# Second block: keys first from the scaled input, the norm in the scores, values last with the output product in quarters

## The chip, the cores and the metric

The kernel runs on all 8 cores of one Trainium2 chip (two dies of four cores). Each core gets the whole input and computes 32 of the 256 tokens of the output. The metric is the device time of the slowest core, in microseconds (us). Most of the program is one static order of instructions on each of five engines: TensorE (PE in the profile), VectorE (DVE), ScalarE (ACT), GpSimd (POOL) and SyncE (SP), which issues most loads. Semaphores tie the engines together.

## The reference

Two blocks follow each other on 256 tokens of width 1024, all in float32. The change touches the front of the second, here cut to what matters:

```python
h = rmsnorm(x, norm1_g[l]) * (1.0 + sc1) + sh1
proj = h @ w_in[l]                       # queries, keys, values of 16 heads
...
s = jnp.einsum('bhqd,bhqkd->bhqk', qb, kg) * scale + bb
s = jnp.where(mb, s, -jnp.inf)
...                                       # softmax, times the values
y = jnp.concatenate([rmsnorm(merge(o_na), out_norm_na_g[l]),
                     rmsnorm(merge(o_dil), out_norm_dil_g[l])], axis=-1) @ w_out[l]
x = x + g1 * y
h2 = rmsnorm(x, norm2_g[l]) * (1.0 + sc2) + sh2
x = x + g2 * peer(h2, ...)                # router, top 16 of 16384 experts, gathered rows
```

Here x is already normed by the first block's last norm, so a token's input to `w_in` is x times a per-feature gain `s1` times one number per token, r, plus a per-feature shift `sh1`. Because r is one number per token, it can be applied behind the weight product, if the shift's own product is carried beside it.

## The kernel before

Activations lie with the features on the 128 partitions and the tokens along the free axis. A weight product works on tiles of 128 output features: a chunk of 1024 x 128 weights (512 KB, one load) comes into one of four places of a ring (`raw`); ScalarE copies its rounded high part (`WH`, `hi`, L526), VectorE or GpSimd subtracts for the low part (`WL`, `lo`, L857 and L1521), and TensorE does eight times three matmuls (high by high, high by low, low by high) into one PSUM bank. A ring place is free for the next `hi` once the tile four chunks earlier is done (`place_free`), and SyncE loads it anew once the low part is made (`load`). The order is written out by hand on every engine.

The first block ends with its output product (`out_part`), after which VectorE and ScalarE make the scaled input x times s1 in two parts, `XGH` and `XGL` (`gained_high` L720, `gained_low` L1205), with two more columns for the shift. The second block then runs on TensorE in this order:

- eight value tiles (`v2_tile`, L1947) from the scaled input, since the norm of the tokens can be applied later; behind the second, `spread` (L1698) adds the squared inputs, which GpSimd has summed (L1616), over the partitions; behind the fifth, `turn_row` turns the norm r to one number per partition, for the value copies (`v_token`, ScalarE L747);
- meanwhile VectorE makes r (L1231 and `newton`) and then the normed, shifted input in two parts into `X1H` and `X1L` (`modulated`, L1239 and L1244, with ScalarE L736), from which come the own tokens' input `hq`;
- eight key tiles (`keys_of`, L2006) from `X1H` and `X1L`. Between them stand the queries of the 32 own tokens (`queries`, L1984), their turn (`queries_turn`), the scores of heads 0 to 7 (`mix_scores`, L2032), the turn of the probabilities (`mix_turn`, L2041) and the value product (`mix_values`, L2052);
- then the second eight heads in the same steps, and the output product in two halves (`cout_part`, L1984 again, 64 matmuls in all), with row sums for the two norms (`row_sums`, L2062).

VectorE copies each key tile (L1356), adds the bias to the scores (`mix_in`, L1276), norms the probabilities (`mix_normed`, L1286), gathers the product (`mix_out`, L1295, and `gained`, L1326) and scales the output product's halves into `z` (L1386, L1393). ScalarE does the exponentials (`mix_exps`) and copies. `turn_rows(1, ...)` (L1991) turns `z`; then come the residual, the last norm, the router (L2128) and the gathers of expert rows. Two tables of the modulation (`ada_tile`, L869) are worked off per step of the first block's attention. The query weights and later the output weights lie in `side`, the router weights (`load_wq`) in `low_home`, `raw` and `plain`.

Of the kernel before, what the change touches and what calls it, by code (L numbers as in the profile page):

```python
# [163 lines left out]
def two_block_kernel(nc, stream, xT, vecs, cI, cB, rows, wsT, adaT, att_bias, skT, causal, peer_u, peer_v, out):  # L164
    with ExitStack() as ctx:
# [27 lines left out]
        mix_min, mix_den, mix_rc = (sb(name, [P, 2, 2]) for name in ("mix_min", "mix_den", "mix_rc"))  # L193
# [11 lines left out]
        zw = nc.alloc_sbuf_tensor_at("zw", [P, 2, T], F32, offset=nc.lookup_mloc(X1).addr)  # L205
        qt = nc.alloc_sbuf_tensor_at("qt", [P, 4, P], F32, offset=nc.lookup_mloc(X1).addr + 2048)
# [43 lines left out]
        F = at("F", 68, [P, KC, T])  # L250
# [4 lines left out]
        ks8 = at("ks8", 40.75, [P, NPAIR, T])  # L255
        qs8 = at("qs8", 48.75, [P, NPAIR, OWN])
        sm = at("sm", 49.75, [P, 2, T])
        pm = at("pm", 51.75, [P, 2, T])
        pT_mix = at("pT_mix", 53.75, [P, 4, P])
# [8 lines left out]
        low_home = [at(f"low_home{n}", kib, [P, CW]) for n, kib in enumerate((8, 12, 16, 20, 68, 72, 0, 4))]  # L268
# [99 lines left out]

        own_f = F[:, :, :].rearrange("p k (c i) -> p k c i", c=NT)[:, :, :, 0:OWN_C]

# [9 lines left out]
        def wq_home(n):  # L380
            if n < KC:
                return low_home[n][:, :]
            slot = (C_K + n % 4) % RING
            return raw[:, slot, :] if n < 12 else plain[:, slot, :]
# [23 lines left out]
        def _(sp):  # L408
# [15 lines left out]
            def place(c):  # L424

                if c >= C_K:
                    return key_block(c - C_K)
# [38 lines left out]
            for k in range(6):  # L468
                load(C_V2 + 3 + k)
            sp.wait_ge(chunk_done, C_BOUT + KC)  # L470
            load_query(0)
            load(C_K + 1)
            load_query(1)
            for m in range(2, 6):
                load(C_K + m)
            sp.wait_ge(chunk_done, C_V2 + KC)
            load_wq(0)
            load_wq(1)
            load(C_K + 6)
            load_wq(2)  # L480
            load_wq(3)
            load(C_K + 7)
            for n in range(KC):
                load_cout(n)
            sp.wait_ge(xh_ready, 5 * KC)
            sp.wait_ge(xl_ready, 5 * KC)
# [21 lines left out]
        def _(act):  # L508
# [224 lines left out]
            def x1_high(n0, shifts, kcs=range(KC)):  # L733
                for kc in kcs:
                    act.wait_ge(xg_ready, kc + 1)
                    act.activation(X1H[:, kc, :], F[:, kc, :], ACT.Identity,  # L736
                                   bias=shifts[:, kc:kc + 1]).then_inc(xh_ready, 1)

            def vf_out(n, bank):
                act.wait_ge(chunk_done, C_V2 + n + 1)  # L740
# [10 lines left out]
            for n in range(2):  # L751
                vf_out(n, 1 + n % 3)
                hi(C_V2 + 4 + n)
            act.wait_ge(m_ready, 4)
            act.activation(nt[:, :], nm[:, :], ACT.Sqrt).then_inc(root_ready, 1)
# [4 lines left out]
            for n in range(2, 6):  # L760
                vf_out(n, 1 + n % 3)
                hi(C_V2 + 4 + n)
                if n >= 3:
                    x1_high(4 * KC, mod[:, 0:8], range(3 * n - 9, min(3 * n - 6, KC)))
            act.wait_ge(r_ready, 3)
            act.activation(nt[:, :], first_mean, ACT.Sqrt).then_inc(root_ready, 1)
            for n in range(2):
                v_token(n, 4 + n)
            vf_out(6, 1)
            hi(C_V2 + 10)  # L770
            for n in range(2, 4):
                v_token(n, 4 + n)

            vf_out(7, 2)

            hi(C_V2 + 11)
# [15 lines left out]
            def own_square(k, src, ready, value, n=KC):  # L792

                act.wait_ge(ready, value)
                if k:
                    act.wait_ge(sqs_ready, k)
                act.activation(sqo[:, 0:n, :], src, ACT.Square).then_inc(osq_ready, 1)
# [6 lines left out]
            for m in range(RING, NPAIR):  # L804
                hi(C_K + m)
                if m == 4:
                    act.wait_ge(q_used, KC)
                    act.activation(z[:, 0, 0:T], ps[:, 2, 0:T], ACT.Copy).then_inc(z_ready, 1)
                    v_token(4, 4)
                    v_token(5, 5)  # L810
                if m == 6:
                    v_token(6, 6)
                    v_token(7, 7)
            mix_exps(0)
            mix_turned(0)
            own_square(0, oo[:, 0:4, :], oo_ready, 1, 4)
            mix_exps(1)
            own_root(0)
            mix_turned(1)
            own_square(1, oo[:, 4:8, :], oo_ready, 2, 4)  # L820
            own_root(1)
            own_square(2, xo[:, :, :], xo_ready, 1)
# [20 lines left out]
            own_square(3, fo[:, :, :], y_ready, 1)  # L843
# [3 lines left out]
        def _(dve):  # L847
# [373 lines left out]
            lo(C_V2 + 4)  # L1221


            dve.wait_ge(psn_ready, 5)
# [4 lines left out]
            lo(C_V2 + 5)  # L1229
            dve.wait_ge(root_ready, 3)  # L1230
            link(dve.reciprocal(R[:, 0, :], nt[:, :]))  # L1231
            newton(R[:, 0, :], nm[:, :], nt[:, :], r_ready)
            dve.wait_ge(r_ready, 3)

            def modulated(k, gains, shifts, r, after=lambda kc: None):

                def low(kc):
                    dve.wait_ge(xh_ready, (4 + k) * KC + kc + 1)
                    dve.scalar_tensor_tensor(out=X1L[:, kc, :], in0=F[:, kc, :], scalar=shifts[:, kc:kc + 1],  # L1239
                                             in1=X1H[:, kc, :].bitcast(F32), op0=ALU.add,  # L1240
                                             op1=ALU.subtract).then_inc(xl_ready, 1)

                for kc in range(KC):
                    dve.scalar_tensor_tensor(out=F[:, kc, :], in0=x[:, kc, :], scalar=gains[:, kc:kc + 1],  # L1244
                                             in1=r, op0=ALU.mult, op1=ALU.mult).then_inc(xg_ready, 1)
                    if kc >= 1:
                        low(kc - 1)
                    after(kc)
                low(KC - 1)

            def between_tiles(kc):

                if kc == 2:
                    lo(C_V2 + 6)
                if kc == 4:
                    rms_tokens(1)
                if kc == 5:
                    lo(C_V2 + 7)
# [95 lines left out]
            for m in range(NPAIR):  # L1354
# [18 lines left out]
                if m == 4:  # L1373
                    mix_in(0)
# [951 lines left out]
```

## Time and profile before

| | us |
|---|---|
| median of 3 runs (lowest, highest) | 577.58 (576.92, 584.02) |
| the profiled execution | 575.29 |
| span of its slowest core, core 1 | 573.5 |
| spans of the 8 cores | 562.3 to 573.5 |

The profile follows core 1 in one execution. Times are counted from the start of its span. PE is TensorE's matmuls, PEld its weight loads. "Idle before" is the time an engine stood before an instruction, with what ended that wait. PEclk is the granted TensorE clock as a share of full speed.

### The profile page before, as it was taken

Reading aid. Unit: us, or ns where it says so; the run is one execution under the profiler, and the core shown is the slowest. Engines: PE = TensorE matmul, PEld = TensorE weight load, DVE = VectorE, ACT = ScalarE, POOL = GpSimd, SP = SyncE. Lnnn points to the kernel's source line nnn. Section 1 sums busy time; section 2 is a strip of 40 time slices with the busy share of each in tenths; the row PEclk is TensorE's granted clock in tenths of the full one; section 3 lists DMA queues with packets and bytes.
Section 4 is the critical chain, followed back from the end, with each engine's and each line's share of the span. In section 5 each row is a group of like instructions: output and inputs, shape, how many; then the busy total and the mean of one; then the engine's idle time right before and its main releaser. Section 6 shows DMA issues by size and latency. Waiting matters only on the chain. (4 is left out here: it accounts for less than half of the span.)

```text
span 573.5 us, 9140 instructions; the slowest of 8 cores (562.3 to 573.5 us)
## 1 busy us (share of the span) xinstructions
PE 453.2 (79%) x3458; PEld 390.5 (68%) x3458; DVE 407.6 (71%) x777; ACT 213.6 (37%) x404; POOL 252.7 (44%) x199
## 2 busy tenths in 40 slices
PE   2889979999999986979899996989976305445665
PEld 2789979999999986978798896989833201111112
DVE  2556899999997999688999876895342953344433
ACT  3744434354454445444455576564120110000001
POOL 0300367999995755455234056210000377653520
PEclk9789999999999999799899998989976757777787
DMA  8997977887877878465566578749980299999980
GB/s 182 297 324 229 334 194 254 260 257 266 264 244 249 275 235 280 162 220 197 184 199 209 168 237 258 262 145 320 329 309 1 87 303 321 325 335 314 320 331 17
DMA packets 38923, 139.02 MB, mean 242 GB/s; under 512 B 4704, under 2 KB 5344, under 8 KB 38368
## 3 DMA queue, kind: packets, MB, share of 16 engines
q1 hardware_dynamic: 22032, 78.47, 42.8%
q0 software_dynamic: 9216, 33.56, 17.8%
q10 hardware_dynamic: 7632, 26.41, 14.5%
q8 instruction: 27, 0.44, 0.3%
q14 instruction: 16, 0.13, 0.1%
HBM read 138.29 MB, written 0.13 MB: 241 GB/s over the span
## 5 line engine op out<-in xcount | busy, mean ns | idle before, releaser
L857 DVE TENSOR_TENSOR WL<-raw,WH 128x1024 fp32r<-128x1024 f32 x86 | 123.2, 1438 | 13.2 <-ACT WH L526 13.2
L526 ACT ACTIVATE WH<-raw 128x1024 fp32r<-128x1024 f32 x104 | 106.5, 1052 | 42.1 <-DMA raw<-stream 18.4
L2170 PE MATMUL ps<-v_rows,wd 128*32 128x512 f32 x128 | 52.9, 809 | 61.5 <-DMA v_rows<-peer_v,ids 61.3
L1660 PE MATMUL ps<-X,WH 128*128 128x256 f32 x528 | 98.7, 288 | 1.8 <-DVE WL L857 1.7
L1660 PEld LDWEIGHTS ps<-X,WH 128*128 128x128 f32 x528 | 83.5, 195 | 2.4 <-DVE WL L857 1.5
L2170 PEld LDWEIGHTS ps<-v_rows,wd 128*32 128x32 f32 x128 | 14.0, 137 | 99.7 <-issue 86.3
L1485 DVE CUSTOM_DVE_ANT_0 u_rows<-u_rows,ps 128x1024 f32<-128x1024 f32 x32 | 37.2, 1218 | 56.3 <-DMA u_rows<-peer_u,ids 56.3
L1660 PE MATMUL ps<-X,WL 128*128 128x256 f32 x264 | 75.5, 286 | 0.0
L869 DVE CUSTOM_DVE_ANT_0 ada<-ada,cb 128x1024 f32<-128x1024 f32 x48 | 69.9, 1456 | 5.9 <-DMA ada<-adaT 5.8
L1623 POOL DMA_INDIRECT u_rows<-peer_u,ids x32 | 31.0, 967 | 81.1 <-DVE ids L1453 72.7
L1521 POOL TENSOR_TENSOR WL<-raw,WH 128x1024 fp32r<-128x1024 f32 x18 | 49.1, 2729 | 37.0 <-ACT WH L526 35.8
L1660 PEld LDWEIGHTS ps<-X,WL 128*128 128x128 f32 x264 | 51.3, 194 | 0.0
L1660 PE MATMUL ps<-WH,X 128*128 128x256 f32 x224 | 43.0, 292 | 1.8 <-DVE WL L857 1.8
L1623 POOL DMA_INDIRECT v_rows<-peer_v,ids x32 | 30.0, 936 | 31.6 <-PE ps L2170 24.3
L1660 PE MATMUL ps<-X2H,WH 128*128 128x256 f32 x128 | 39.2, 306 | 1.5 <-DVE tmp L1136 1.5
L1660 PE MATMUL ps<-YH,WH 128*128 128x256 f32 x128 | 36.2, 283 | 2.9 <-DVE WL L857 2.3
L1660 PEld LDWEIGHTS ps<-WH,X 128*128 128x128 f32 x224 | 36.8, 200 | 2.1 <-ACT V L560 2.0
L839 ACT ACTIVATE acts<-dots 128x4 f32<-128x4 f32 x8 | 1.6, 205 | 96.8 <-DVE dots L1485 96.8
L1660 PE MATMUL ps<-X2H,WL 128*128 128x256 f32 x128 | 37.5, 293 | 0.0
L1660 PE MATMUL ps<-X2L,WH 128*128 128x256 f32 x128 | 37.5, 293 | 0.0
L1660 PE MATMUL ps<-YL,WH 128*128 128x256 f32 x128 | 36.0, 281 | 0.0
L1660 PE MATMUL ps<-YH,WL 128*128 128x256 f32 x128 | 36.0, 281 | 0.0
(291 smaller groups left out, 1135.3 us busy)
## 6 DMA issues: line engine op xcount, KB each, us to landing
raw<-stream SPq DMA_DIRECT2D x108, 512.0 KB, 5.6
ada<-adaT ACTq DMA_DIRECT2D x47, 512.0 KB, 5.0
side<-stream SPq DMA_DIRECT2D x16, 512.0 KB, 11.1
low_home<-stream SPq DMA_DIRECT2D x8, 512.0 KB, 15.5
plain<-stream SPq DMA_DIRECT2D x4, 512.0 KB, 17.0
x<-xT ACTq DMA_DIRECT2D x2, 512.0 KB, 10.6
raw<-stream SPq DMA_DIRECT2D x4, 256.0 KB, 9.6
ws<-wsT SPq DMA_DIRECT2D x1, 1024.0 KB, 10.3
```

The costliest lines, as they stand in the source:

```text
L526: act.activation(part_of(WH, c), raw_of(c), ACT.Copy).then_inc(h_done, 1)
L839: act.activation(acts[:, cols], dots[:, cols], ACT.Gelu).then_inc(gelu_ready, 1)
L857: dve.tensor_tensor(part_of(WL, c), raw_of(c), part_of(WH, c).bitcast(F32), ALU.subtract).then_inc(l_done, 1)
L869: dve.tensor_tensor_reduce(ada[:, n % 2, :], ada[:, n % 2, :], cb[:, :], 1.0, 0.0, ALU.mult, ALU.add, st2).then_inc(ada_sum, 1)
L1485: dve.tensor_tensor_reduce(row, row, h_rows, 1.0, 0.0, ALU.mult, ALU.add, dots[:, i:i + 1]).then_inc(dot_done, 1)
L1521: pool.tensor_tensor(part_of(WL, c), raw_of(c), part_of(WH, c).bitcast(F32), ALU.subtract).then_inc(pool_low, 1)
L1623: pool.indirect_dma_start(row, None, table, bass.IndirectOffsetOnAxis(ap=ids[:, i:i + 1], axis=0)).then_inc(came, 16)
L1660: mm = pe.matmul(out_ap, a(kc), b(kc), start=(first and kc == 0 and i == 0), stop=(last and kc == KC - 1 and i == 2))
L2170: mm = pe.matmul(ps[i % GROUP * OWN:(i % GROUP + 1) * OWN, 6 + b, :], wd[:, i, :], v_rows[:, i % V_RING, b * 512:(b + 1) * 512], start=(i ...
```

## The change

Keys and values change places: `keys_of` and `values_of` both call `gained_tile`, which is the old `v2_tile` on the scaled input. The keys therefore come without the norm, with a column more for the shift (258 columns in `ks8`); `mix_in` multiplies the scores by r and adds the shift's score. `modulated` and its buffer `F` go. The queries' input `hq` is made in three operations from x. The values come behind the keys, with their turns behind each next tile. The output product is cut into four quarters, `cout_part(kk)`, between and behind the last value tiles, and the value product into three parts. The row sums take their squares straight from `sqo`. SyncE loads the first four router blocks during the first block's attention (`x1_home`, where X1 lay), two more ahead of the value weights, and the output weights earlier.

Core of the diff:

```diff
@@ SyncE
             for c in range(RING * (len(later) + 1), C_V2):
                 load(c)
+                if c >= C_QG + 8 and (c - C_QG) % 2 == 0 and c < C_QG + 16:
+                    sp.wait_ge(chunk_done, VB_CHUNK + 1)
+                    load_wq((c - C_QG) // 2 - 4)
...
+            for k in range(5, 8):
+                load(C_V2 + k)
             load_wq(4)
             load_wq(5)
+            load(C_K)
+            load(C_K + 1)
+            for n in range(4):
+                load_cout(n)
+            load(C_K + 2)
+            for n in range(4, KC):
+                load_cout(n)
+            load(C_K + 3)
             sp.wait_ge(x_free, 1)
             load_wq(6)
             load_wq(7)
+            for m in range(4, KC):
+                load(C_K + m)
@@ VectorE
+            def key_out(m):
+                dve.wait_ge(chunk_done, C_V2 + m + 1)
+                dve.tensor_copy(ks8[:, m, :], ps[:, (1, 0)[m % 2], 0:T + 2]).then_inc(k_ready, 1)
...
-            modulated(0, s1, mod[:, 0:8], R[:, 0, :], between_tiles)
-            dve.tensor_tensor(by_chunk(hq[:, :, :]), own_f,
...
+            link(dve.tensor_tensor(by_chunk(hq[:, :, :]), own_x, own_r, ALU.mult))
+            link(dve.tensor_tensor(by_chunk(hq[:, :, :]), by_chunk(hq[:, :, :]), by_feature(s1), ALU.mult))
+            dve.tensor_tensor(by_chunk(hq[:, :, :]), by_chunk(hq[:, :, :]), by_feature(mod[:, 0:8]), ALU.add).then_inc(hq_ready, 1)
...
-                dve.scalar_tensor_tensor(out=sm[:, :, :], in0=ps[:, 4:6, 0:T], scalar=-HD ** -0.5, in1=bias[:, half, :, :],
-                                         op0=ALU.mult, op1=ALU.subtract).then_inc(mix_s, 1)
+                shift = mix_shift[:, half, :]
+                link.mark(dve.tensor_scalar(shift, ps[:, 4:6, T], -HD ** -0.5, None, ALU.mult))
+                link(dve.tensor_tensor(sm[:, :, :], ps[:, 4:6, 0:T], R[:, 0, :].unsqueeze(1).broadcast_to([P, 2, T]), ALU.mult))
+                for h in range(2):
+                    dve.scalar_tensor_tensor(out=sm[:, h, :], in0=sm[:, h, :], scalar=shift[:, h:h + 1], in1=bias[:, half, h, :],
+                                             op0=ALU.add, op1=ALU.subtract).then_inc(mix_s, 1)
@@ TensorE
+            keys_of(0)
+            spread(2, sacc_done, 24, tmp[5][:, :])
+            spread(3, sacc_done, 24, tmp[2][:, :], at0=T)
+            keys_of(1)
+            keys_of(2)
+            pe.wait_ge(r_ready, 3)
+            turn_row(R[:, 0, :])
+            keys_of(3)
+            queries()
+            keys_of(4)
+            queries_turn()
+            keys_of(5)
+            for m in range(4):
+                mix_scores(m)
+            keys_of(6)
+            keys_of(7)
+            mix_turn(0)
+            values_of(0)
+            for m in range(4, 8):
+                mix_scores(m)
+            values_of(1)
+            values_turn(0)
...
+            values_of(5)
+            values_turn(4)
+            mix_values(0)
+            mix_turn(1)
+            values_of(6)
+            values_turn(5)
+            cout_part(0)
+            row_sums(0)
+            cout_part(1)
+            mix_values(1)
+            values_of(7, lambda: values_turn(6))
+            row_sums(1)
+            cout_part(2)
+            values_turn(7)
+            mix_values(2)
+            cout_part(3)
+            row_sums(2)
```

TensorE, end of the first tile of the second block, before (XGH and XGL are the scaled input's parts, `sacc_done` counts GpSimd's additions of squares):

```order
L1947 MATMUL ps<-XGH,WH 128x258 [waits xl_ready]
L1947 MATMUL ps<-XGL,WH 128x258
L1947 MATMUL ps<-XGH,WL 128x258
L1947 MATMUL ps<-XGH,WH 128x258 [waits l_done,x_ready]
L1947 MATMUL ps<-XGL,WH 128x258
```

and now:

```order
L1926 MATMUL ps<-XGH,WH 128x258 [waits xl_ready]
L1926 MATMUL ps<-XGL,WH 128x258
L1926 MATMUL ps<-XGH,WL 128x258
L1676 MATMUL ps<-tmp,ones 128x256 [waits sacc_done] x2
L1926 MATMUL ps<-XGH,WH 128x258 [waits l_done,x_ready]
L1926 MATMUL ps<-XGL,WH 128x258
```

The two spreads (L1676) have moved from behind the second tile to behind the first.

ScalarE around the copy of the queries (`z`), before (`q_used` counts the query blocks that TensorE has used; the `WH` rows are high parts of weights):

```order
L741 ACTIVATE vF<-ps 128x258 [waits chunk_done]
L526 ACTIVATE WH<-raw 128x1024 [waits chunk_done,raw_in1]
L526 ACTIVATE WH<-raw 128x1024 [waits chunk_done,raw_in2]
L808 ACTIVATE z<-ps 128x256 [waits q_used]
L747 ACTIVATE vC<-ps,small 128x128 [waits rtok_ready,vt_mm]
```

and now:

```order
L755 ACTIVATE nt<-first_mean 128x256 [waits r_ready]
L527 ACTIVATE WH<-raw 128x1024 [waits chunk_done,raw_in0]
L527 ACTIVATE WH<-raw 128x1024 [waits chunk_done,raw_in1]
L527 ACTIVATE WH<-raw 128x1024 [waits chunk_done,raw_in2]
L785 ACTIVATE z<-ps 128x256 [waits q_used]
L527 ACTIVATE WH<-raw 128x1024 [waits chunk_done,raw_in3]
L527 ACTIVATE WH<-raw 128x1024 [waits chunk_done,raw_in0]
L765 ACT_TABLE_LOAD
```

The weight copy ahead of `z` waits for key tile 4 now, which stands behind the queries on TensorE; before, the one ahead of it waited for key tile 0, which stood in front of them.

## Rows read from the trace of the kernel before

**Rows 1.** The page's first line: the core that is shown and its span.

```profile
span 573.5 us, 9140 instructions; the slowest of 8 cores (562.3 to 573.5 us)
```

**Rows 2.** The chain of waits: start, duration (us), what ran, times how many.

```profile
355.29 4.91 PE ps L1947 x27
...
361.06 5.79 PE ps L1947 x48
...
386.46 3.59 PE ps L1984 x64
...
399.31 0.22 PE ps L1991 x2
399.53 2.87 PE ps L2006 x24
...
415.72 1.07 PE ps L2032 x16
...
428.79 0.49 DVE z L1393
...
429.33 0.70 PE ps L1991 x2
```

**Rows 3.** Busy time by stretches: PE, PEld, DVE, ACT, POOL, granted clock, DMA share, GB/s.

```profile
355.00:360.00 5.00, 4.71 (x27) 4.72 (x28) 4.56 (x4) 2.84 (x5) 3.87 (x3) 0.66 0.43 77
380.00:385.00 5.00, 3.59 (x20) 3.62 (x21) 4.93 (x9) 2.29 (x7) 0.00 (x0) 0.74 0.28 87
385.00:390.00 5.00, 5.00 (x75) 3.22 (x73) 3.86 (x9) 1.06 (x1) 0.00 (x0) 0.92 1.02 342
390.00:420.00 30.00, 27.33 (x270) 24.72 (x266) 13.26 (x27) 10.62 (x24) 0.00 (x0) 1.00 0.97 321
...
425.00:430.00 5.00, 4.31 (x42) 1.67 (x42) 2.12 (x11) 0.20 (x1) 0.00 (x0) 0.50 0.48 191
```

**Rows 4.** TensorE in order of time: start, duration, [idle before <- releaser].

```profile
381.41 0.48 PE L2006 MATMUL ps<-X,WH 128*128 128x256 f32 x2 [1.96 <-ACT vF L741]
...
407.37 0.66 PE L2041 MATMUL ps<-idio,pm 128*128 128x128 f32 x4 [1.31 <-DVE pm L1286]
...
420.34 0.66 PE L2041 MATMUL ps<-idio,pm 128*128 128x128 f32 x4 [1.69 <-DVE pm L1286]
...
424.90 1.51 PE L1984 MATMUL ps<-side,yof 128*32 128x256 f32 x12 [1.01 <-DVE yof L1326]
```

**Rows 5.** GpSimd in order of time, the last sums of squares.

```profile
353.99 5.17 POOL L1616 TENSOR_TENSOR tmp<-tmp 128x256 f32<-128x256 f32 x4 [3.06 <-ACT tmp L722]
```

**Rows 6.** VectorE in order of time: norm, scores with bias, row norm.

```profile
363.32 1.75 DVE L1231 RECIPROCAL R<-nt 128x256 f32<-128x256 f32 x1 [0.21 <-ACT nt L755]
...
366.36 0.42 DVE L880 TENSOR_TENSOR R<-R,nt 128x256 f32<-128x256 f32 x1
...
403.10 0.69 DVE L1276 SCALAR_TENSOR_TENSOR sm<-ps,bias 128x512 f32<-128x512 f32 x1 [0.24 <-PE ps L2032]
...
426.97 0.16 DVE L1333 TENSOR_SCALAR r_own<-ps 128x1 f32<-128x1 f32 x1 [1.71 <-PE ps L2062]
...
428.17 0.16 DVE L1344 TENSOR_TENSOR r_own<-r_own 128x1 f32<-128x1 f32 x1
```

**Rows 7.** ScalarE in order of time: queries' copy, value copies, weight copy, table load.

```profile
390.12 0.38 ACT L808 ACTIVATE z<-ps 128x256 f32<-128x256 f32 x1 [2.53 <-PE ps L1984]
390.40 1.13 ACT L747 ACTIVATE vC<-ps,small 128x128 f32<-128x128 f32 x4
...
399.40 1.06 ACT L526 ACTIVATE WH<-raw 128x1024 fp32r<-128x1024 f32 x1 [0.79 <-PE ps L2006]
400.48 1.28 ACT L783 ACT_TABLE_LOAD   x1
```

**Rows 8.** The modulation's blocks: VectorE in order of time, then their time to landing.

```profile
268.38 1.23 DVE L869 CUSTOM_DVE_ANT_0 ada<-ada,cb 128x1024 f32<-128x1024 f32 x1 [1.57 <-DMA ada<-adaT]
...
DMA to landing us min/median/max: 3.3/4.9/6.1
```

More of the change, by code:

```diff
@@ L750, in _ @@
             hi(C_V2 + 3)
[L751 to L755, printed above, removed]
+            hi(C_V2 + 4)
             act.wait_ge(th_ready, NPAIR)
@@ L802, in own_root @@
                 act.activation(r_own[:, k, 1, 0:n], r_own[:, k, 0, 0:n], ACT.Sqrt).then_inc(oroot_ready, 1)
[L804 to L813, printed above, removed]
+            act.wait_ge(q_used, KC)
+            act.activation(z[:, 0, 0:T], ps[:, 2, 0:T], ACT.Copy).then_inc(z_ready, 1)
+            hi(C_K + 1)
+            hi(C_K + 2)
             mix_exps(0)
+            hi(C_K + 3)
             mix_turned(0)
-            own_square(0, oo[:, 0:4, :], oo_ready, 1, 4)
+            vf_out(0, 1)
+            hi(C_K + 4)
+            vf_out(1, 0)
+            v_token(0, 3)
             mix_exps(1)
-            own_root(0)
-            mix_turned(1)
-            own_square(1, oo[:, 4:8, :], oo_ready, 2, 4)
+            hi(C_K + 5)
+            vf_out(2, 1)
+            v_token(1, 2)
+            hi(C_K + 6)
+            vf_out(3, 0)
+            v_token(2, 3)
+            hi(C_K + 7)
+            vf_out(4, 1)
+            v_token(3, 2)
+            vf_out(5, 0)
+            v_token(4, 3)
+            own_square(oo[:, 0:4, :], oo_ready, 1, 0, 4)
+            mix_turned(1)
+            own_root(0)
+            vf_out(6, 1)
+            v_token(5, 2)
+            own_square(oo[:, 4:6, :], oo_ready, 2, 4, 2)
+            v_token(6, 3)
+            vf_out(7, 0)
+            v_token(7, 2)
+            own_square(oo[:, 6:8, :], oo_ready, 3, 6, 2)
             own_root(1)
-            own_square(2, xo[:, :, :], xo_ready, 1)
+            act.wait_ge(osum_mm, 2)
+            own_square(xo[:, :, :], xo_ready, 1)
             own_root(2)
@@ L1232, in _ @@
             newton(R[:, 0, :], nm[:, :], nt[:, :], r_ready)
+            lo(C_V2 + 5)
+            key_out(2)
             dve.wait_ge(r_ready, 3)
[L1235 to L1249, printed above, removed]
@@ L1381, in _ @@
-            mix_in(1)
+            dve.wait_ge(x_free, 1)
+            link(dve.tensor_tensor(xo[:, :, :], xo[:, :, :], per_feature(vec[:, V_FG:V_FG + KC]), ALU.mult))
+            key_out(4)
+            lo(C_K)
+            dve.wait_ge(z_turn, 1)
+            dve.tensor_copy(by_block(qs8[:, :, :]), turned(6)).then_inc(qt_ready, 1)
+            key_out(5)
+            mix_in(0)
+            key_out(6)
+            lo(C_K + 2)
+            mix_normed(0)
+            key_out(7)
+            lo(C_K + 3)
@@ L1943, in v2_tile @@
                 for kc in range(KC):
-                    if n == 0:
+                    if first:
                         pe.wait_ge(xl_ready, 3 * KC + kc + 1)
+                    if kc == 4 and middle is not None:
+                        middle()
                     for i, (a, b) in enumerate(((wh, XGH), (wh, XGL), (wl, XGH))):
@@ L2042, in mix_turn, with mix_values @@
                 mm.then_inc(mix_pt, 1)
-            def mix_values(half):
-                pe.wait_ge(mix_pt_out, half + 1)
-                pe.wait_ge(v_out, 32)
-                if half:
-                    pe.wait_ge(oo_ready, half)
-                for j in range(4):
-                    pair = slice((4 * half + j) * P, (4 * half + j + 1) * P)
+            def mix_values(k):
+                first, last = ((0, 4), (4, 6), (6, 8))[k]
+                pe.wait_ge(mix_pt_out, min(k, 1) + 1)
+                pe.wait_ge(v_out, 16 + 2 * last)
+                if k:
+                    pe.wait_ge(oo_ready, k)
+                else:
+                    pe.wait_ge(rtok_ready, 2)
+                for j in range(last - first):
+                    pair, q = slice((first + j) * P, (first + j + 1) * P), (first + j) % 4
```

315 lines of the change are left out of this document (119 added, 196 removed).

## The prediction

> **What bounds the kernel now.** I read the page first: it shows core 1, the slowest, with a span of 573.5 us [rows 1]. The profiled execution took 575.29 us, so 1.8 us lie around the span; the median of the three runs is 577.58 us, 2.3 us more. Then I read the chain of waits in the second block. From 355.29 us, where the last eighth of the first value tile starts, to 429.33 us, where the turned output product starts, it is nearly all TensorE: tiles of 24 matmuls at 2.9 us each (48 in 5.79; a key tile in 2.87) [rows 2]. Behind it stand a norm, the router and the gathers of expert rows, which the change leaves alone; what is won or lost by 429.33 moves the end by about as much. So one stretch of 74.0 us counts.
>
> Next I read the clock by stretches [rows 3]: 0.66 from 355 to 360 us, 0.74 and 0.92 between 380 and 390, 1.00 from 390 to 420, then 0.50 from 425, which of the two levels (1.2 and 2.4 GHz) is the lower. Last, TensorE's pauses [rows 4]: 1.96 us before the first key tile (it waits for the normed, shifted input), 1.31 us at the first turn of probabilities, and 1.69 and 1.01 us, with a shorter one between, in the second half.
>
> The work itself, at the full clock: 15 tiles of 2.9 (43.5), queries 3.6, spreads and turns about 3.3, scores 1.2, value products 3.5, output product 3.9, the rest of the first tile and row sums 0.8, together about 60 us [rows 2]. So 14 us of the 74 are pauses or half clock: low clock after 355 (0.34 of 5 us at twice the time, 1.7), the pause and low clock at the keys (1.96 and 1.7), 1.31 at the turn, and some 7 behind 415.7, where 13.6 us hold 6.7 of work (scores, two turns, a value product, the output product).
>
> **What the change removes and adds.** The 16 weight tiles stay 16, of 24 matmuls. Sixteen column operations of VectorE and eight of ScalarE for the shifted input go; three operations for the queries' input and, per half, a product with the norm, two additions and a tiny shift replace one fused operation. About 1.2 us more per half of VectorE (0.69 us for a 512-wide operation [rows 6]), which is idle for 17 of 30 us in that stretch [rows 3]; only the first half is waited for, below. The pauses at the keys and in the second half of the attention go. I walk the new order with before's durations, from 355.29 us.
>
> Spread: in the new order the two sums are spread directly behind the first tile, which ends near 356.1. They wait for the squares, whose last four additions on GpSimd end at 353.99 + 5.17 = 359.16 [rows 5]. Before, a second tile lay in between and hid this. TensorE now stands 3.1 us, inside a stretch where the clock was already low. I let it stay low as long as it did before behind its break (0.34 of 5 us is 3.4 us at half clock): spreads 1.2, then a key tile half slow. First 356.1, then 359.2, 360.4, and the second key tile ends at 364.2; before, two tiles, spreads and a third were done at 363.6. At the full clock it would be 363.0, the other bound. Queued behind the spreads are all later tiles.
>
> Norm: the root's reciprocal on VectorE now follows the copy of key tile 1. Copy 0.42, then from reciprocal to last product 363.32 to 366.78 in before, 3.5 us [rows 6]: ready at 368.1. The third tile ends at 367.1, so TensorE waits 1.0 us for it at the turn, then a tile: 371.25. The queries' input (a weight split 1.2, a key copy, three operations of 0.43) is ready at 371.1, in time. Queries 3.6: 374.85. Key tile 4: 377.75.
>
> Queries' copy: on ScalarE it stands behind a weight copy that must wait for that key tile (its ring place), so it starts at 378.8 and ends at 379.2 (1.06 and 0.38 [rows 7]); the turn waits 1.45 us. Before, the copy followed the queries directly. Then turn, key tile 5, four scores: 382.9; tiles 6 and 7: 388.7.
>
> First softmax: two ScalarE weight copies come first, the second behind tile 6 (385.8 to 386.9); then the table load 1.28, two exponentials 1.1, VectorE's 0.9: 390.2 [rows 6, 7]. TensorE waits 1.45 us. Turn 0.4, six value tiles with the other scores and five turns: 409.7. Value product 1.7, the second turn of probabilities 0.4, a tile and a turn 3.1: 414.9.
>
> Quarters: 0.97, sums 0.35, 0.97; then 0.5 us of waiting for a copied value pair (two of 0.28 [rows 7], a row root before it), product 0.9, the last tile and a turn 3.1, sums 0.2, third quarter 0.97, turn 0.2, 0.6 of waiting for the last pair, product 0.9, then VectorE's sum and gain, 1.01 us of waiting as before [rows 4], fourth quarter 0.97, sums 0.2: 426.7. Now the second half's row norm stands behind the last quarter instead of beside it: 426.97 to 428.33 in before, 1.4 us [rows 6], and the combination 0.49 [rows 2]. Turned at 428.6, against 429.33. So the new walk has some 13 us of pauses and low clock in place of 14: -0.7 us. At a full clock the turn itself is 0.22 and not 0.70: -0.4 [rows 2].
>
> Early loads: four router blocks of 512 KB are now loaded during the first block's attention. VectorE already waits 1.57 us there for a modulation block, while such a load takes 4.9 us (median) [rows 8]. A block at 321 GB/s takes 1.63 us [rows 3], so four cost between 0 and 6.5 us; loads of weights have some 10 us until use. I take 0.6, two loads that overlap by a fifth of a block each, near the lower end because only the modulation loads are that late. The Trainium skill bears on it, in "DMA: Bandwidth & Descriptors", section "Issuing engines are not separate DMA queues": loads from several issuing engines run on the same engines and interleave. By that rule each early block delays the modulation block beside it, and the term would be its upper end.
>
> Clock: three new pauses of 1.0 to 1.45 us lie where the clock was 1.00. The 1.31 us pause at 407 was followed by matmuls at the full rate; the 1.96 us pause at 381 was followed by a low clock in two stretches (0.26 and 0.08 of 5 us missing, 1.7 us lost) [rows 3, 4]. So between 0 and 5.1 us; they resemble the 1.31 row most, and I take 0.8. [...] The trace has a pause of either kind.
>
> Sum: -0.7 - 0.4 + 0.6 + 0.8 = +0.3, against 575.3: **575.6, say 576 us**; on the median's footing it would be 578.
>
> **The rivals.** A, the tile stream is fed better than I walk it: VectorE and ScalarE have room (13 and 11 of 30 us busy [rows 3]), and my pauses at the spread, the norm, the queries' copy, the softmax and the pairs (3.1, 1.7, 1.0, 1.45, 1.45, 1.1) are 9.8 us in all. If half vanish it is 571; all, 566. Against it: each follows from the order in which one engine must work.
>
> B, slower: the clock falls at the three pauses (5.1 instead of 0.8, +4.3) and, once lost in the last quarters, stays at 0.50 to the end as it did before from 425 on [rows 3]: some 4 us of matmuls at twice the time, +4. That gives 584. It decides if the granted clock is 0.50 behind the last value tile. [...] For it: the tail of before. Against: the last tile now lies inside that tail.
>
> C, slower by transfers: the early blocks each cost their full 1.63 us (+5.9 over my 0.6): 582. Eight output blocks and two router blocks also go out ahead of the fifth value tile's weights; ten at 1.63 are 16 us, about the time until they are used. The skill's page on DMA, named above, stands behind this one. Against: of the modulation loads only a few are waited for today.
>
> D, the norm moved into the scores lengthens the softmax so that nothing is won at the keys: my walk has it (1.2 of the 1.45 us), so it is no number of its own.
>
> **How the numbers follow.** My forecast 0.60 (572 to 580), A 0.18 (571), B 0.14 (584), C 0.06 (582), others 0.02. The range from 569 to 583 takes in half of A and most of B and C, and the 2 us between the execution and the median. A change of 2% is 11.5 us, about what a measurement of this kernel can tell from none: even A in full just reaches it, and B stays short. So faster by over 2% 0.03, within 2% 0.94, slower 0.03.
>
> **What would show it.** Right: TensorE standing some 3 us behind its first tile with GpSimd's additions as the releaser; about 1 to 1.5 us each at the turn of the norm, the queries' turn and the first turn of probabilities; value tiles at 2.9 us back to back; the output product's turn within 3 us of 429. Wrong: no pause at the spread (A); a granted clock of 0.50 between 364 and 414 (B); VectorE waiting over 2 us more for modulation blocks between 255 and 285 us, or the second block starting later by it (C).

## The result and the profile after

The changed kernel takes 584.74 us (median of 4 runs, 583.38 to 586.72); the kernel before, run beside it, 580.8 us (576.92 to 584.18). The ratio is 1.0136, with a 95% interval of 1.0092 to 1.018; it compares only the runs in which neither die was slowed, so it is larger than the two medians give. Within 2% that counts as no change, but the kernel is slower: 0.0136 of 577 us are 7.8 us, where +0.3 us was forecast, and 584.74 us lies outside the range of 569 to 583. A second set of runs on another chip gave 1.0105 (1.0075 to 1.0136).

The page of the changed kernel shows core 6. The stages are read on core 1, the core of the rows of before, which is nearly as long:

```profile
span 583.4 us, 9225 instructions; the slowest of 8 cores (569.3 to 583.4 us)
```

Span and mean granted clock of cores 1, 6 and 7:

```profile
core 1: 582.6 us, clock 0.908
...
core 6: 583.4 us, clock 0.867
core 7: 577.7 us, clock 0.869
```

The chain of waits of core 1 in the second block (start, duration, what ran, times how many) answers to [rows 2]. The last eighth of the first tile starts 3.91 us before the spreads, at 359.77:

```profile
363.68 2.08 PE ps L1676 x4
365.76 4.69 PE ps L1926 x24
370.47 0.43 DVE ks L1222
370.90 1.67 DVE R L1233
...
377.66 3.59 PE ps L1942 x64
381.25 3.11 PE ps L1926 x24
...
389.75 3.09 PE ps L1926 x24
392.92 1.06 ACT WH L527
394.00 1.28 ACT L765
...
397.37 0.66 PE ps L1999 x4
398.02 2.90 PE ps L1926 x24
...
433.05 0.24 DVE oo L1290
433.31 0.24 DVE yof L1295
433.60 1.05 PE ps L1942 x14
...
436.83 0.45 PE ps L1949 x2
```

From 359.77 to the turned output product at 436.83 are 77.1 us; in before it was 74.0 from 355.29 to 429.33 [rows 2]. TensorE's own pauses on core 1, with their releasers, answer to [rows 4]:

```profile
363.68 2.08 PE L1676 MATMUL ps<-tmp,ones 128*128 128x256 f32 x4 [2.90 <-POOL tmp L1594]
...
374.32 0.44 PE L1689 MATMUL ps<-idio,R 128*128 128x128 f32 x2 [0.99 <-DVE R L878]
...
385.82 0.44 PE L1949 MATMUL ps<-idio,z 128*128 128x128 f32 x2 [1.48 <-ACT z L785]
...
397.37 0.66 PE L1999 MATMUL ps<-idio,pm 128*128 128x128 f32 x4 [1.65 <-DVE pm L1279]
...
433.60 1.07 PE L1942 MATMUL ps<-side,yof 128*32 128x256 f32 x16 [0.81 <-DVE yof L1295]
```

These are the pauses of the forecast (3.1, 1.0, 1.45, 1.45 and 1.01 us). The stretches of core 1, with columns as in [rows 3], show where the clock was low:

```profile
360.00:365.00 5.00, 2.10 (x6) 1.62 (x7) 2.95 (x3) 3.68 (x4) 3.34 (x3) 0.50 0.87 225
365.00:370.00 5.00, 5.00 (x24) 4.82 (x24) 1.98 (x3) 0.42 (x1) 0.00 (x0) 0.53 0.97 363
370.00:375.00 5.00, 4.01 (x34) 3.80 (x33) 4.39 (x7) 1.77 (x3) 0.00 (x0) 1.00 0.38 154
...
390.00:420.00 30.00, 28.36 (x248) 27.59 (x247) 19.31 (x31) 15.29 (x35) 2.40 (x1) 1.00 0.84 293
420.00:430.00 10.00, 9.59 (x148) 8.20 (x150) 2.11 (x10) 4.02 (x10) 0.00 (x0) 1.00 0.21 62
430.00:435.00 5.00, 3.19 (x54) 2.00 (x46) 0.78 (x4) 0.88 (x3) 0.00 (x0) 1.00 0.30 107
```

So the clock is 0.50 behind the spreads' pause and stays low for a whole key tile, which takes 4.69 us and not 2.9; from 370 to 435 us it is 1.00, through all the later pauses and through the tail that ran at 0.50 before.

But the second block already starts late. VectorE in the first block's attention, core 1, in order of time, with its wait for a modulation block in brackets [rows 8], and the landing times of these blocks from 255 to 290 us (least, median, most):

```profile
267.51 1.23 DVE L867 CUSTOM_DVE_ANT_0 ada<-ada,cb 128x1024 f32<-128x1024 f32 x1 [3.13 <-DMA ada<-adaT]
...
DMA to landing us min/median/max: 4.2/6.1/10.3
```

To put numbers on it, two stretches were taken from the trace of every core, the median of the eight standing in the table (for A of the changed kernel that of cores 0 to 5, as the clock of the other two was lower). A runs from the last matmul of the tile ahead of the first block's attention (L1772; L1794 before) to the first matmul of the second block's first tile (L1926; L1947): attention and output product of the first block. B runs from ScalarE's last copy of the second block's input (`XGH`, L721; L720) to the turned output product (L1949; L1991).

| kernel (one profiled execution each) | A, us | B, us | ratio to before (95%) |
|---|---|---|---|
| before | 116.6 | 74.6 | 1 |
| changed | 119.3 | 77.6 | 1.0136 (1.0092 to 1.018) |
| changed, once more | 119.4 | 77.6 | 1.0105 (1.0075 to 1.0136) |
| router blocks late | 116.1 | 77.7 | 1.0071 (1.0037 to 1.0105) |
| early, no hold | 119.2 | 77.5 | 1.0132 (1.0031 to 1.0233) |
| hold alone | 116.5 | 77.6 | none |
| before, with early blocks | 119.9 | 74.5 | 1.0048 (1.0023 to 1.0073) |
| spreads later | 118.3 | 72.7 | 1.0013 (0.997 to 1.0057) |
| copies first | 119.6 | 75.4 | 1.0054 (1.0009 to 1.01) |
| sums first | 117.0 | 76.6 | 1.0067 (1.0028 to 1.0105) |
| all edits | 116.0 | 71.4 | 0.9953 (0.992 to 0.9986) |
| all, queue spaced | 116.1 | 70.4 | 0.9969 (0.9947 to 0.999) |
| and low part on VectorE | 116.3 | 70.3 | 0.9942 (0.9915 to 0.9969) |
| and router blocks in the gap | 116.6 | 68.4 | 0.99 (0.9859 to 0.9941) |

The wait for the raw weights between A and B is about the same in both kernels (6.1 us before, 5.7 and 5.9 after). What follows the turn, up to the end, took 143.5 us before, 145.4 and 143.0 after (medians of the cores); over all the kernels of the table it lies between 142.1 and 145.4 us, so no loss is shown there. A and B carry the loss: 2.8 + 3.0 = 5.8 us in the second set, where the ratio of 1.0105 is 6.0 us of 575.3.

### The profile page after: what moved, and what is told of

It is laid out like the page before. It is cut to its first block, busy times and chain, and to the rows that moved or that the text cites. A ratio compares the mean times of both kernels' runs of the same rounds, so it can differ in the third digit from the quotient of the medians.

```text
span 583.4 us, 9225 instructions; the slowest of 8 cores (569.3 to 583.4 us)
## 1 busy us (share of the span) xinstructions
PE 464.0 (80%) x3506; PEld 400.9 (69%) x3506; DVE 405.8 (70%) x771; ACT 210.9 (36%) x397; POOL 251.6 (43%) x199
## 4 chain that ended last, share of the span: by engine, by line
PE 28%; DMA 11%; POOL 6%; DVE 5%; issue 5%; ACT 2%; ACTq 0%; POOLq 0%; DVEq 0%
DMA v_rows<-peer_v,ids 8%; PE ps L1926 7%; PE ps L1638 5%; PE ps L2155 4%; POOL u_rows L1601 3%; PE ps L1813 2%; PE ps L1832 2%; DMA raw<-stream 2%; POOL v_rows L1601 2%; PE ps L1942 1%; PE ps L2113 1%; PE ps L1791 1%; DMA ada<-adaT 1%; ACT WH L527 1%; POOL tmp L1594 1%
## 5 line engine op out<-in xcount | busy, mean ns | idle before, releaser
L855 DVE TENSOR_TENSOR WL<-raw,WH 128x1024 fp32r<-128x1024 f32 x86 | 127.1, 1483 | 15.8 <-ACT WH L527 15.8
L867 DVE CUSTOM_DVE_ANT_0 ada<-ada,cb 128x1024 f32<-128x1024 f32 x48 | 68.5, 1426 | 6.7 <-DMA ada<-adaT 6.5
L1499 POOL TENSOR_TENSOR WL<-raw,WH 128x1024 fp32r<-128x1024 f32 x18 | 47.9, 2665 | 46.5 <-ACT WH L527 45.2
L1601 POOL DMA_INDIRECT u_rows<-peer_u,ids x32 | 30.8, 964 | 75.4 <-DVE ids L1431 66.0
L1638 PE MATMUL ps<-X2H,WH 128*128 128x256 f32 x128 | 42.1, 329 | 0.0
L1926 PE MATMUL ps<-XGH,WH 128*128 128x258 f32 x128 | 38.9, 304 | 3.2 <-DVE XGL L1203 3.2
L1638 PE MATMUL ps<-X2H,WL 128*128 128x256 f32 x128 | 40.2, 314 | 0.0
L1638 PE MATMUL ps<-X2L,WH 128*128 128x256 f32 x128 | 40.2, 314 | 0.0
L1926 PE MATMUL ps<-XGL,WH 128*128 128x258 f32 x128 | 36.9, 289 | 0.0
L1926 PE MATMUL ps<-XGH,WL 128*128 128x258 f32 x128 | 36.9, 288 | 0.0
```

Of the source, the lines that this page charges most:

```text
L855: dve.tensor_tensor(part_of(WL, c), raw_of(c), part_of(WH, c).bitcast(F32), ALU.subtract).then_inc(l_done, 1)
L867: dve.tensor_tensor_reduce(ada[:, n % 2, :], ada[:, n % 2, :], cb[:, :], 1.0, 0.0, ALU.mult, ALU.add, st2).then_inc(ada_sum, 1)
L1499: pool.tensor_tensor(part_of(WL, c), raw_of(c), part_of(WH, c).bitcast(F32), ALU.subtract).then_inc(pool_low, 1)
L1601: pool.indirect_dma_start(row, None, table, bass.IndirectOffsetOnAxis(ap=ids[:, i:i + 1], axis=0)).then_inc(came, 16)
L1638: mm = pe.matmul(out_ap, a(kc), b(kc), start=(first and kc == 0 and i == 0), stop=(last and kc == KC - 1 and i == 2))
L1926: mm = pe.matmul(ps[:, bank, 0:T + 2], a(kc), b[:, kc, :], start=(kc == 0 and i == 0), stop=(kc == KC - 1 and i == 2))
```

## The experiments

The theory after the first look had two halves. Early blocks: the four router blocks loaded in the first block's attention delay modulation blocks and weights there. Pauses: the second block pays more for its new waits than it wins at the keys. The rivals were a hold in SyncE's queue (it waits for a tile's end before it issues the first router block, and weight loads stand behind that wait), and a loss in the second block alone.

**Router blocks late.** The four loads leave the attention:

```
-                if c >= C_QG + 8 and (c - C_QG) % 2 == 0 and c < C_QG + 16:
-                    sp.wait_ge(chunk_done, VB_CHUNK + 1)
-                    load_wq((c - C_QG) // 2 - 4)
...
             for m in range(4, KC):
                 load(C_K + m)
+            for n in range(4):
+                load_wq(n)
```

> The changed kernel with its four early router blocks loaded in the second block, behind the last value weights, instead of in the first block's attention. Held: SyncE's queue stood on its wait for the tile of the first block's value weights and five transfers then ran together. Bandwidth: each early block took its 1.63 us wherever it stood. Both expect the first block's attention and output product (end of the tile ahead of it to the first key tile of the second block) to fall from 118.8 to 121.2 us to the 116.6 us of the kernel before, on cores at an undisturbed clock, and the time by 2 to 4.5 us, to 580 to 583 us. A third theory, that the loss lies in the second block alone, expects 585 us and no change in that stretch. The second block (end of its input to the turned output product) stays at 77.6 us by all three.

A was 116.1 us, on all eight cores between 115.7 and 117.2; B 77.7. The time was 580.93 us, the ratio 1.0071. So the loss in A is the early blocks', and the theory that puts all in the second block falls; what is left of the ratio, 4.1 us of 575.3, is B's 3.1 us and 1 us that the interval does not tell from nothing.

**Early blocks without the hold, and the hold alone.** One moves each early block behind the next weight load (`(c - C_QG) % 2 == 1`, from `C_QG + 9`); the other keeps the wait at `C_QG + 8` and loads the blocks late.

> The changed kernel with the four early router blocks still in the first block's attention, each behind the next weight load of SyncE's queue, so that the queue no longer stands on its wait before a weight load. Held: the stretch falls to 116.6 to 117.5 us as without early blocks, the time to 580 to 583 us. Bandwidth: it stays at 118.8 to 121.2 us and the time near 585.

> The changed kernel with the wait in SyncE's queue left where it was, but the four router blocks loaded late as in the run without early blocks: the hold priced without the transfers. Held: the stretch stays above 117.5 us, up to 120. Bandwidth: 116.6 us.

Without the hold A is 119.2 us (118.7 to 121.1), with the hold alone 116.5 (114.8 to 118.2): the hold costs next to nothing on the median, the transfers cost. The run of the hold alone gave no ratio; it is read by its stretches.

**Early blocks in the kernel before.** Four extra blocks, at the same places of the queue, into memory that is free there:

```
+                if c >= C_QG + 8 and (c - C_QG) % 2 == 0 and c < C_QG + 16:
+                    sp.wait_ge(chunk_done, VB_CHUNK + 1)
+                    n = (c - C_QG) // 2 - 4
+                    sp.dma_start(x1_home[:, n, :], stream[C_WQ + n % 4 * 4 + n // 4]).then_inc(extra_in, 16)
```

> The kernel before, with four extra blocks of 512 KB loaded in the first block's attention at the places of the changed kernel's early router blocks, into memory that is free there; its own router loads stay, and nothing reads the extra ones. Bandwidth: the first block's stretch rises from 116.6 to 117.6 to 119.6 us, the time by 1 to 3 us (ratio 1.002 to 1.006), the second block stays at 74.6 us. Rival (early blocks cost only together with the new second block): 116.6 us and a ratio of 0.998 to 1.002.

A rises to 119.9 us, a little more than expected, B stays at 74.5, the ratio is 1.0048: 3.3 us in A and 2.8 us by the ratio for the blocks alone, without any other part of the change. The sums of waits on core 1 in this run (who waited for whom: us in total, times, longest) show the way from the transfer to TensorE:

```profile
DVE ada L876 <- DMA ada<-adaT: 6.8, 3, 3.9
...
PE ps L1820 <- POOL qs L1600: 3.0, 1, 3.0
```

The same, in the changed kernel and in the one with the blocks late:

```profile
DVE ada L867 <- DMA ada<-adaT: 5.1, 4, 3.1
...
PE ps L1791 <- POOL qs L1571: 2.3, 1, 2.3
```

```profile
DVE ada L866 <- DMA ada<-adaT: 2.1, 3, 1.0
```

VectorE stands on the modulation block; the rotary products behind it in its order come late, GpSimd's sums (`qs`) after them, and TensorE's scores last. With the router blocks late TensorE shows no wait of 0.2 us or more for `qs`. On core 1 of the changed kernel this wait, 2.3 us, is the whole difference in A (118.8 us against 116.5). That the modulation blocks are the link is read from these waits; no run moved the modulation loads by themselves.

**Spreads later.** The sums are spread behind the second key tile, the norm is turned behind the fourth, and VectorE does the norm and the queries' input ahead of its weight parts:

```
             keys_of(0)
+            keys_of(1)
             spread(2, sacc_done, 24, tmp[5][:, :])
             spread(3, sacc_done, 24, tmp[2][:, :], at0=T)
-            keys_of(1)
             keys_of(2)
+            keys_of(3)
             pe.wait_ge(r_ready, 3)
             turn_row(R[:, 0, :])
-            keys_of(3)
             queries()
```

> The changed kernel with the two sums spread behind the second key tile, the turned norm behind the fourth (before the queries), and VectorE's order to match; early blocks as in the changed kernel. Pauses (the second block pays for the spreads' wait on GpSimd and the norm): TensorE's pause at the spreads falls from 2.9 to 3.3 us to under 1 us, that at the norm's turn (1.0 us) goes or moves to the queries; the second block (end of its input to the turned output product) falls from 77.6 to 73.5 to 75 us, the time to 581 to 582. Rival (the tiles only stand elsewhere, as the norm's arithmetic behind the spreads sets the queries' start): the stretch stays above 76.5 us. Third, the low clock behind the raw weights' wait: the two tiles ahead of the spreads then run at half clock, and a gain of under 2 us stays.

B fell by 4.9 us to 72.7, more than expected, and below before's 74.6. In the chain of core 1 a whole tile now runs ahead of the spreads, which follow it at once, at 0.88 us instead of 2.08:

```profile
348.49 4.98 PE ps L1926 x27
353.46 0.88 PE ps L1676 x4
...
360.62 3.66 PE ps L1942 x64
```

Of TensorE's pauses at the spreads and at the norm's turn, 3.9 us together, only this one is left in front of the queries (idle time in brackets):

```profile
360.62 2.58 PE L1942 MATMUL ps<-side,hq 128*32 128x256 f32 x44 [0.29 <-DVE hq L1243]
```

That is 3.6 us of pause and 1.2 us of spreads at the full clock. The low clock did not go: the tile ahead of the spreads now has it (27 matmuls in 4.98 us), as it had before the change (4.91 [rows 2]). The ratio, 1.0013, still holds the early blocks.

**Copies first, sums first.** The one puts the queries' copy ahead of `hi(C_K)` and the exponentials ahead of `hi(C_K + 2)`; the other exchanges two calls in the tail:

```
-            cout_part(3)
             row_sums(2)
+            cout_part(3)
```

> The changed kernel with ScalarE's copy of the queries ahead of the high part of the first value weights, and the first half's exponentials ahead of the high part of the third; VectorE's low part of the third then follows the first softmax's norm. Pauses: TensorE's waits of 1.5 us at the queries' turn and 1.6 us at the first turn of probabilities go, and the second block (end of its input to the turned output product) falls from 77.6 to 74.0 to 75.0 us, the time by 3 us. Rival (the waits only change their releaser: a weight's high or low part comes late for a value tile, or the bank of a key tile is freed late): the stretch falls by under 1.5 us.

> The changed kernel with the row sums of the last quarter ahead of the last quarter of the output product instead of behind it, so that the second half's row norm (1.4 us) runs beside that quarter (1.05 us). Pauses: the second block falls from 77.6 to 76.3 to 76.8 us, the time by about 1 us. Rival (the sums wait for ScalarE's square and push the quarter back by as much): 77.3 to 77.8 us.

Copies first gave B = 75.4 us, 2.2 less, short of the 2.6 to 3.6 expected: the queries' turn no longer waits, the turn of probabilities still waits 0.45 to 0.47 us (cores 1 and 2) for VectorE's softmax. On core 2 of that run GpSimd subtracts a weight's low part (first row), and one of VectorE's four additions of the scores, whose operands all lie in SBUF, takes 2360 ns where 482 is the median (second row: least, median, most):

```profile
381.35 2.38 POOL L1499 TENSOR_TENSOR WL<-raw,WH 128x1024 fp32r<-128x1024 f32 x1 [7.43 <-ACT WH L527]
```

```profile
L1269 DVE SCALAR_TENSOR_TENSOR sm<-sm,mix_shift,bias x4: 471/482/2360, 381.7 to 393.3; 128x256 f32<-128x256 f32 x4
```

The changed kernel has the same long addition on every core (2.40 to 2.42 us), in front of the first turn of probabilities.

Sums first gave B = 76.6 us, 1.0 less, as expected. The ratio alone could not have shown 1 us: its interval is 4.4 us wide, and A happened to be 117.0 us in the profiled execution.

**All of these, with the router blocks late.**

> All edits that the theory of early blocks and pauses names, together: router blocks late, sums spread behind the second key tile, the queries' copy and the exponentials ahead of weight copies, row sums ahead of the last quarter. If they add up: first block's stretch 116.5 us (118.8 to 121.2 in the changed kernel), second block 68 to 70.5 us (77.6), time 571 to 575 us, under the kernel before (ratio 0.985 to 0.997). Rival (behind the pauses the weight stream or VectorE's tile copies bind): second block above 71 us and a time within 0.5% of the kernel before.

A was 116.0, B 71.4 us, the ratio 0.9953: a little faster than before, but B is on the rival's side of 71, and of the 8.1 us that the three single edits won in B (4.9, 2.2 and 1.0), 6.2 came. The chain of core 2 shows what binds. A weight block issued at 364.74 us takes 16.83 us to land, behind eight output blocks and two router blocks that SyncE had issued within 8 us:

```profile
364.74 16.83 DMA raw<-stream
```

Seven of the eight cores have such a landing in their chain (16.8 to 19.1 us).

**The queue spaced, and the low part on VectorE.** The first run reorders SyncE's queue; the second also takes `C_V2 + 9`, the second value weights, out of the set whose low parts GpSimd makes.

```
-            load_wq(4)
-            load_wq(5)
             load(C_K)
             load(C_K + 1)
-            for n in range(4):
-                load_cout(n)
-            load(C_K + 2)
...
+            for k in range(4):
+                load_cout(2 * k)
+                load_cout(2 * k + 1)
+                load(C_K + 2 + k)
```

> All edits together as before, and SyncE's queue in another order: the eight output blocks two at a time between the value weights, all router blocks behind the sixth value weights. Collision (in the run with all edits a value weight waited behind eight output and two router blocks, 16.8 us from issue to landing): no wait for a raw value weight is left in the chain, the second block falls from 71.4 to 68.5 to 70 us on most cores, the time to 571 to 574 us, ratio to the kernel before 0.988 to 0.996. Rival (the queue's order does not bind; what is left is VectorE's softmax): second block stays above 70.5 us.

> The same, and the low part of the second value weights on VectorE behind the first softmax instead of on GpSimd. Port (VectorE's addition of the scores, whose operands all lie in SBUF, takes 2.4 us while GpSimd subtracts and 0.48 alone): that operation falls to 0.5 us and the second block by 1 to 2 us against the run with the spaced queue. Rival (VectorE's own 1.23 us for the low part holds the next key tile's copy or the second value tile): no gain, or a loss up to 1 us.

Spacing gave B = 70.4 us and a ratio of 0.9969, less than expected: on core 2 a weight block still takes 16.70 us to land, this time behind router blocks. Four cores have a landing of 16.0 to 18.0 us in their chain, and their B is 70.8 to 75.5 us; on the four without one it is 67.9 to 70.0. With the low part on VectorE the slow addition is gone:

```profile
L1266 DVE SCALAR_TENSOR_TENSOR sm<-sm,mix_shift,bias x4: 477/480/485, 379.0 to 389.5; 128x256 f32<-128x256 f32 x4
```

but B only went from 70.4 to 70.3, so the expected 1 to 2 us did not show. The ratio fell by 1.6 us, with intervals that overlap: a gain is neither shown nor excluded. Six cores have a landing of 14.6 to 18.2 us in their chain, core 2 this one, and their B is 69.2 to 73.5 us; on the two without one it is 66.8 and 68.4. So late weights set B in this run, and can have hidden what VectorE won:

```profile
385.73 15.09 DMA raw<-stream
```

**Router blocks in the gap.** In the run with the low part on VectorE SyncE's queue issued nothing from 360.5 to 369.0 us (core 2). Four router blocks go there, four behind the last value weights.

```
             load(C_K)
+            for n in range(4):
+                load_wq(n)
             load(C_K + 1)
```

> The run with the spaced queue and VectorE's low part, with the first four router blocks directly behind the first value weights, where the queue has a gap (the first 8 us of the second block's third tile on), and the other four behind the last value weights. Collision (from 369 to 420 us some 33 blocks of 512 KB were in flight without a gap, so value weights waited 15 us): the stretch from 369 us carries four blocks less ahead of the value weights, the last value tiles run without a wait for weights, and the second block falls from 70.3 to 67 to 69.5 us, the time to 569 to 573 us, ratio 0.985 to 0.993. Rival (the end of the stretch is held by the router's own blocks, the same bytes in all): second block as before or the router later, ratio 0.993 to 0.997.

B was 68.4 us on the median and 68.0 to 69.0 on all cores, the ratio 0.99 (0.9859 to 0.9941): the lowest of all, 1% under the kernel before and so still within 2%. Three cores have a landing of 12.4 to 13.1 us left in their chain. On core 1 TensorE is busy for 29.72 of 30 us, with the DMA share at 1.01:

```profile
380.00:410.00 30.00, 29.72 (x306) 28.05 (x304) 17.14 (x32) 15.11 (x36) 0.00 (x0) 1.00 1.01 322
```

**The changed kernel once more.**

> The changed kernel again, beside the others on one chip: first block's stretch 117 to 120.5 us, second block 77.6 us, ratio to the kernel before 1.007 to 1.014. If the second block's 3 us were an accident of one profile, it would lie below 76 us.

A was 119.4, B 77.6 us, as expected. One core of this run differed from the others: on core 2 the raw weights came earlier (3.1 us of waiting between A and B against 5.9 on the median core), the spreads waited 1.64 us and not 2.90, the granted clock stayed at 1.00 (0.50 on core 1 in the stretch of its spreads), and B was 73.8 us:

```profile
351.77 1.13 PE L1676 MATMUL ps<-tmp,ones 128*128 128x256 f32 x4 [1.64 <-POOL tmp L1594]
```

```profile
350.00:355.00 5.00, 3.36 (x25) 3.13 (x24) 4.96 (x6) 3.31 (x4) 1.57 (x2) 1.00 1.00 325
```

The run without the hold sets the two effects apart. On its core 1 TensorE waited as here, 1.12 us in front of the last part of the first tile and 1.64 at the spreads, but the clock was 0.56 over the spreads and the tile behind them, which together took 6.64 us; on core 2 here it was 1.00, and they took 4.03. B was 76.5 us there and 73.8 here. So of the 3.8 us under 77.6, the shorter wait is worth 1.1 and the full clock 2.7, and together they are more than the 3.0 us that the second block lost. The same two waits were followed by either level of the clock, so their length alone does not decide it; what does stays open.

## Why the prediction was wrong

**Early loads, +0.6: the step that failed first.** They cost 2.8 us, not 0.6 (119.4 against 116.6 us in A; 3.3 for the same blocks in the kernel before). The text chose near the lower end "because only the modulation loads are that late". That looked at how many loads were late, not at who stands behind one: VectorE's instructions run in their written order, and a modulation block that lands after up to 10.3 us instead of up to 6.1 holds the rotary products of the next query, and with them TensorE. The rule of the Trainium skill that was weighed there ("DMA: Bandwidth & Descriptors", section "Issuing engines are not separate DMA queues": loads from several engines interleave on the same engines) had the direction right, and the trace agrees with that (the landings of up to 10.3 us). The upper end of 6.5 us that the prediction drew from it was not reached: four blocks cost some 0.7 us each and not 1.63.

**The new walk of the second block, -0.7: the step that failed second.** It forecast a second block 0.7 us shorter, 1.1 with the turn; B became 3.0 us longer. The pauses are right in place, releaser and size, and value tiles at 2.90 us stand back to back. What was mis-sized is the low clock at the spreads and the work between the pauses. Behind the start of the last eighth of the first tile, on core 1:

| event | forecast | measured |
|---|---|---|
| spreads start | 3.9 | 3.9 |
| second tile ends | 8.9 | 10.7 |
| queries start | 16.0 | 17.8 |
| first turn of probabilities | 34.9 | 37.6 |
| first quarter | 59.6 | 62.7 |
| output product turned | 73.3 | 77.1 |

The first gap is the low clock. The walk entered 1.2 us for it (364.2 instead of 363.0). It lasted through the spreads and nearly the whole tile (0.50 and 0.53): they took 2.08 + 4.69 = 6.77 us, where before had 0.86 and 2.90, so it cost 3.0 us, 1.8 more than entered (1.3 on the median of cores 0 to 5). The other 2 us are many small excesses, nearly all in one direction: a tile behind the queries or the scores takes 3.1 us and was entered as 2.9, the turn of probabilities 0.66 and not 0.4, the value products of a pair 1.08 and not 0.9, the first softmax's wait 1.65 and not 1.45. The rows of before had the 0.66 at the turns [rows 4]. Before was taken as measured and after was built from rounded pieces, so a difference of 0.7 us was smaller than the sum's own error. One reading of before was off too, though the sum does not use it: its third tile was done at 363.96 us (361.06 and half of 5.79 [rows 2]), not at 363.6.

**Turn at the full clock, -0.4**: the turn took 0.45 us on core 1 instead of 0.70, but 0.69 on cores 0, 3 and 4, while the kernel before had 0.44 on cores 0 and 3. The term belongs to the core and the execution and not to the change; that it came out shorter on core 1 is luck.

**Clock at the new pauses, +0.8**: nothing. Behind the pauses of 0.99, 1.48 and 1.65 us at the norm, the queries and the probabilities it stayed at 1.00. The low clock came at the spreads: on every core of both executions of the changed kernel that waited 2.90 us or more there, it was 0.55 to 0.73 over the spreads and the next tile.

**The rivals.** A did not come: no forecast pause vanished. B did not come: the clock was 1.00 behind the last value tile. C, the early blocks, came with its sign, a later start of the second block; VectorE waited 4.0 us on core 1 for modulation blocks between 255 and 290 us against 2.1, 1.9 more where C named over 2. Its price came at less than half. The ten blocks ahead of the value weights, which C also names, did not hold the changed kernel; they did once the pauses were gone, in the run with all edits. No rival held what happened: nearly half of C and a second block that loses 3 us. The two terms that failed, the early loads and the low clock at the spreads, had both been entered near their favourable ends.

## What to carry to other kernels

A transfer moved into a stretch that has room for its bytes is not free (the DMA share of core 1 from 255 to 290 us was 0.58 before and 0.79 with the early blocks): ask which engine stands on the transfer beside it, and what that engine does next. A wait that stands behind a first tile should have another tile's work in front of it; here that exchange, with the turn of the norm a tile later, won 4.9 us. And a walk of twenty steps rounded to tenths can't decide a difference under 1 us: walk the old order with the same rounded pieces and take the difference of the two walks.

## What the runs showed of the hardware

VectorE's addition with all operands in SBUF took 2.36 us beside a GpSimd subtraction (2.40 to 2.42 on the eight cores of the changed kernel) and 0.48 us without one. The Trainium skill states the rule in "SBUF — State Buffer", section "Who interferes with whom": a VectorE instruction with two inputs in SBUF contends with a GpSimd instruction that reads SBUF; the trace agrees, and moving the subtraction to VectorE removed the long one.

TensorE waited 1.12 and 1.64 us at the same places on two cores, and the granted clock behind it was 1.00 on one and 0.56 on the other; the low one cost 2.6 us over the spreads and one tile (6.64 us against 4.03). All the pauses of 0.99 to 1.65 us later in the second block of the changed kernel left it at 1.00 on core 1.

Four early blocks of 512 KB cost between 0.4 and 3.3 us from one execution to the next (A from 117.0 to 119.9 us against 116.6). Why one execution pays so much less is not settled. Nor was it tried whether the blocks would be free in a later part of the first block, as in its output product.
